# Sample attention scores two steps ahead in two PSUM banks, transposes behind the scores

### What does this kernel compute?

```python
def moba_sample(q, k, v, cache_k, cache_v, page_table):
    ...
        k_full = cache_k[page_table[:, :c * ppb]].astype(f32).reshape(DB, c, MOBA_BLOCK, H, Dh)
        kmean = jnp.mean(k_full, axis=2)
        gate = jnp.einsum('bthd,bjhd->bhtj', qf, kmean)
        _, sel = lax.top_k(gate, n_sel)
    ...
    l_new = jnp.where(causal, jnp.einsum('bthd,bshd->bhts', qf, k.astype(f32)), -jnp.inf)
    parts.append((l_new, v, 'bhts,bshd->bthd'))
    probs = jax.nn.softmax(jnp.concatenate([lp for lp, _, _ in parts], axis=-1) * scale, axis=-1)
    ...
    for pr, (_, vals, spec) in zip(jnp.split(probs, cuts, axis=-1), parts):
        out = out + jnp.einsum(spec, pr, vals.astype(f32))
```

### What was edited?

From step 4 on the scores of step i + 2 are computed behind the value products of step i, in bank 6 or 7 by turns. The transposes of step i + 1 come right behind these scores instead of at the start of step i + 1, and their copy on ScalarE comes ahead of the exponential of step i + 2. The value products share bank 5 with the transposes, so the transposes of a step wait until the value products of the step before have been copied out. The lowest value and the gate sum follow the scores. The transpose of a finished pair's output (out_turn) goes to a score bank.

```diff
@@ -253,6 +253,26 @@
 LAST_CHUNK = max(i for i, part in CHUNK_AT)
 
 
+AHEAD_FROM = 4
+
+
+def scores_in(i):
+
+    if i < AHEAD_FROM:
+        return (i + 1,)
+    return tuple(n for n in ((i + 1, i + 2) if i == AHEAD_FROM else (i + 2,)) if n < STEPS)
+
+
+def scores_bank(i):
+
+    return 6 + i % 2
+
+
+def turned_early(i):
+
+    return AHEAD_FROM + 1 < i < STEPS
+
+
 def fill_behind(i):
 
     return next(f for f in range(FILLS) if fill_step(f) - RING >= i)
@@ -513,6 +533,10 @@
 
             return ps[:, bank, 0:HP * LATE_T].rearrange("p (a n) -> p a n", a=HP)
 
+        def rows_bank(p):
+
+            return scores_bank(PER * (p + 1) + 12) if p < PAIRS - 1 else 5
+
         def cols_of(c):
 
             return slice(SEQ, T) if c is None else slice(c * C, (c + 1) * C)
@@ -1057,20 +1081,22 @@
                 if i == 0:
                     e.wait_ge(sa_q, 4)
                     e.wait_ge(qks_done, 2)
-                else:
-                    e.wait_ge(sa_ex, i)
-                    e.wait_ge(sa_gs, i)
+                elif i > 1:
+                    e.wait_ge(sa_ex, i - 1)
+                    e.wait_ge(sa_gs, i - 1)
+                if i > PER and i % PER == 14:
+                    e.wait_ge(sa_oo, i // PER + 1)
                 if j == 0:
                     for s in range(2):
                         for hp in range(HP):
-                            m_ = e.matmul(ps[32 * hp:32 * hp + 32, 7, 0:NS], qbd[:, (2 * p + s) * HP + hp, :], qks[:, HP + hp, :],
+                            m_ = e.matmul(ps[32 * hp:32 * hp + 32, scores_bank(i), 0:NS], qbd[:, (2 * p + s) * HP + hp, :], qks[:, HP + hp, :],
                                           start=(s == 0), stop=(s == 1))
                 else:
                     f = step_fill(i)
                     e.wait_ge(kv_fill[slot_of(f)], 64 * nth_fill(f))
                     for s in range(2):
                         for hp in range(HP):
-                            m_ = e.matmul(ps[32 * hp:32 * hp + 32, 7, 0:BLK], qbd[:, (2 * p + s) * HP + hp, :],
+                            m_ = e.matmul(ps[32 * hp:32 * hp + 32, scores_bank(i), 0:BLK], qbd[:, (2 * p + s) * HP + hp, :],
                                           kvring[slot_of(f)][:, 2 * s:2 * s + 2, hp * PAGE:(hp + 1) * PAGE],
                                           start=(s == 0), stop=(s == 1))
                 m_.then_inc(sa_lg, 1)
@@ -1079,7 +1105,7 @@
 
                 e.wait_ge(sa_ex, i + 1)
                 if i:
-                    e.wait_ge(sa_tc, i)
+                    e.wait_ge(sa_oe, i)
                 if i % PER == 0:
                     t_ = e.transpose(ps[0:NS, 5, 0:P], pe_[i % 2][:, 0:NS], ident)
                 else:
@@ -1090,28 +1116,28 @@
             def pv_step(i):
 
                 e.wait_ge(sa_tc, i + 1)
-                if i:
-                    e.wait_ge(sa_oe, i)
-                if i > PER and i % PER == 12:
-                    e.wait_ge(sa_oo, i // PER + 1)
                 if i % PER == 0:
                     for s in range(2):
                         for hp in range(HP):
-                            m_ = e.matmul(ps[32 * hp:32 * hp + 32, 6, 0:P], pT[i % 2][0:NS, 2 * s, 32 * hp:32 * hp + 32],
+                            m_ = e.matmul(ps[32 * hp:32 * hp + 32, 5, 0:P], pT[i % 2][0:NS, 2 * s, 32 * hp:32 * hp + 32],
                                           vsm[0:NS, hp * P:(hp + 1) * P], start=(s == 0), stop=(s == 1))
                 else:
                     f = step_fill(i)
                     for k in range(4):
                         for hp in range(HP):
-                            m_ = e.matmul(ps[32 * hp:32 * hp + 32, 6, 0:P], pT[i % 2][:, k, 32 * hp:32 * hp + 32],
+                            m_ = e.matmul(ps[32 * hp:32 * hp + 32, 5, 0:P], pT[i % 2][:, k, 32 * hp:32 * hp + 32],
                                           kvring[slot_of(f)][:, k, WA + hp * P:WA + (hp + 1) * P], start=(k == 0), stop=(k == 3))
                 m_.then_inc(sa_pv, 1)
 
             def out_turn(p):
 
                 e.wait_ge(sa_ob, p + 1)
-                e.wait_ge(sa_oe, min(STEPS, PER * (p + 1) + 12))
-                e.transpose(ps[:, 6 - p // (PAIRS - 1), 0:P], acc[0], ident).then_inc(sa_ot, 1)
+                if p < PAIRS - 1:
+                    e.wait_ge(sa_ex, PER * (p + 1) + 13)
+                    e.wait_ge(sa_gs, PER * (p + 1) + 13)
+                else:
+                    e.wait_ge(sa_oe, STEPS)
+                e.transpose(ps[:, rows_bank(p), 0:P], acc[0], ident).then_inc(sa_ot, 1)
 
             def chunk_stage(n):
 
@@ -1216,7 +1242,7 @@
 
             qk_step(0)
             for i in range(STEPS):
-                if i:
+                if i and not turned_early(i):
                     turn_step(i)
                 chunk_stage(CHUNK_AT.get((i, 0)))
                 end_work(i, 0)
@@ -1225,8 +1251,10 @@
                 if i == 0:
                     turn_step(i)
                 pv_step(i)
-                if i + 1 < STEPS:
-                    qk_step(i + 1)
+                for n in scores_in(i):
+                    qk_step(n)
+                if turned_early(i + 1):
+                    turn_step(i + 1)
                 chunk_stage(CHUNK_AT.get((i, 2)))
                 end_work(i, 2)
                 if i > PER and i % PER == 11:
@@ -1423,7 +1451,7 @@
                 e.wait_ge(sa_lo, i + 1)
                 if i >= 2:
                     e.wait_ge(sa_tp, i - 1)
-                e.activation(pe_[i % 2][:, 0:w], ps[:, 7, 0:w], ACT.Exp, bias=low[p % 2][:, j:j + 1], scale=-1.0,
+                e.activation(pe_[i % 2][:, 0:w], ps[:, scores_bank(i), 0:w], ACT.Exp, bias=low[p % 2][:, j:j + 1], scale=-1.0,
                              accum_out=esum[p % 2][:, j:j + 1]).then_inc(sa_ex, 1)
 
             def o_out(i):
@@ -1431,7 +1459,7 @@
                 if i >= OPS:
                     e.wait_ge(own["acc"], i - OPS + 1)
                 e.wait_ge(sa_pv, i + 1)
-                e.activation(op[:, i % OPS, :], ps[:, 6, 0:P], ACT.Copy).then_inc(sa_oe, 1)
+                e.activation(op[:, i % OPS, :], ps[:, 5, 0:P], ACT.Copy).then_inc(sa_oe, 1)
 
             def weights(p):
 
@@ -1529,15 +1557,18 @@
 
             exp_step(0)
             for i in range(STEPS):
-                pt_out(i)
+                if not turned_early(i):
+                    pt_out(i)
                 attention(UNIT_AT.get((i - 1, 3)))
                 chunk_copies(CHUNK_AT.get((i, 0)))
                 end_work(i, 0)
                 chunk_copies(CHUNK_AT.get((i, 1)))
                 attention(UNIT_AT.get((i, 1)))
                 o_out(i)
-                if i + 1 < STEPS:
-                    exp_step(i + 1)
+                if turned_early(i + 1):
+                    pt_out(i + 1)
+                for n in scores_in(i):
+                    exp_step(n)
                 chunk_copies(CHUNK_AT.get((i, 2)))
                 end_work(i, 2)
                 chunk_copies(CHUNK_AT.get((i, 3)))
@@ -2044,11 +2075,11 @@
                 p, j = i // PER, i % PER
                 e.wait_ge(sa_lg, i + 1)
                 if j == 0:
-                    d = ps[:, 7, 0:NS]
+                    d = ps[:, scores_bank(i), 0:NS]
                     e.tensor_tensor(d, d, cst[:, CV["newm"] + p * NS:CV["newm"] + (p + 1) * NS], ALU.add).then_inc(sa_gs, 1)
                     e.wait_ge(sa_gs, i + 1)
                 else:
-                    d = ps[:, 7, 0:BLK]
+                    d = ps[:, scores_bank(i), 0:BLK]
                 e.tensor_reduce(low[p % 2][:, j:j + 1], d, AX.X, ALU.min).then_inc(sa_lo, 1)
 
             def gate_step(i):
@@ -2056,7 +2087,7 @@
                 p, j = i // PER, i % PER
                 if j:
                     e.wait_ge(sa_ex, i + 1)
-                    e.tensor_reduce(gsum[p % 2][:, j - 1:j], ps[:, 7, 0:BLK], AX.X, ALU.add).then_inc(sa_gs, 1)
+                    e.tensor_reduce(gsum[p % 2][:, j - 1:j], ps[:, scores_bank(i), 0:BLK], AX.X, ALU.add).then_inc(sa_gs, 1)
 
             def compare(p):
 
@@ -2120,7 +2151,7 @@
                     for s in range(2):
                         b = 2 * p + s
                         i = e.tensor_copy(oa[r, :, SEQ + b * DT:SEQ + (b + 1) * DT],
-                                          ps[r, 6 - p // (PAIRS - 1), 0:P].rearrange("p (a n) -> p a n", a=HP)[:, :, 16 * s + 8 * half:16 * s + 8 * half + 8])
+                                          ps[r, rows_bank(p), 0:P].rearrange("p (a n) -> p a n", a=HP)[:, :, 16 * s + 8 * half:16 * s + 8 * half + 8])
                 i.then_inc(sa_oo, 1)
 
             def chunk_out(n):
@@ -2266,13 +2297,13 @@
                 end_work(i, 0)
                 att_first(UNIT_AT.get((i, 1)))
                 chunk_out(CHUNK_AT.get((i, 1)))
-                if i + 1 < STEPS:
-                    low_step(i + 1)
+                for n in scores_in(i):
+                    low_step(n)
                 att_second(UNIT_AT.get((i, 1)))
                 chunk_out(CHUNK_AT.get((i, 2)))
```

(4 more changed lines are left out.)

### What does the profiler show before the change?

One profiled execution on the slowest core, in us unless ns is written; L12 is line 12 of the kernel. 1 busy time (PEld: TensorE's weight loads), 2 busy tenths in 40 slices (PEclk: granted clock), 3 DMA queues, 4 the chain that ended last, 5 costly groups with the idle time before them and its releaser, 6 DMA issues. The chain is left out here.

```text
span 1273.1 us, 33392 instructions
## 1 busy us (share of the span) xinstructions
PE 1198.2 (94%) x14384; PEld 1094.0 (86%) x14384; DVE 699.3 (55%) x1089; ACT 412.6 (32%) x776; POOL 424.5 (33%) x300
## 2 busy tenths in 40 slices
PE   6999998998989898988889999999999999999997
PEld 6998997676766676656779999999999999999997
DVE  6467797354555553585593224247787877740003
ACT  5142331432333333323542122334333333341210
POOL 3343354011101110110252423635555555564440
PEclk9999998999999999999989999999999999999999
DMA  5222144989798898789712212312222222222222
GB/s 217 100 98 73 67 135 163 411 331 361 299 340 335 306 338 323 289 288 394 312 66 80 84 38 95 121 45 84 83 84 83 84 83 83 96 92 91 69 82 75
DMA packets 58853, 216.30 MB, mean 170 GB/s; under 512 B 6673, under 2 KB 9106, under 8 KB 57938
## 3 DMA queue, kind: packets, MB, share of 16 engines
q1 hardware_dynamic: 58706, 214.17, 46.0%
HBM read 207.78 MB, written 6.37 MB: 168 GB/s over the span
## 5 line engine op out<-in xcount | busy, mean ns | idle before, releaser
L703 PE MATMUL ps<-buffer_at 128*128 128x288 f32 (+2 forms) x5760 | 776.3, 297 | 6.2 <-DVE buffer_at L2299 5.2
L703 PEld LDWEIGHTS ps<-buffer_at 128*128 128x128 f32 x5760 | 769.6, 190 | 13.1 <-POOL buffer_at L1640 6.9
L1640 POOL TENSOR_TENSOR buffer_at<-buffer_at 128x1024 fp32r<-128x1024 f32 (+1 forms) x118 | 315.2, 2676 | 398.8 <-ACT buffer_at L1332 398.2
L1332 ACT ACTIVATE buffer_at<-buffer_at 128x1024 fp32r<-128x1024 f32 (+1 forms) x118 | 129.2, 1100 | 361.4 <-PE ps L703 266.5
L1692 POOL TENSOR_TENSOR buffer_at<-buffer_at 128x256 f32<-128x256 f32 x45 | 40.3, 925 | 321.1 <-DVE buffer_at L1949 321.1
L2052 DVE TENSOR_REDUCE buffer_at<-ps 128x1 f32<-128x256 f32 (+1 forms) x68 | 28.0, 412 | 104.0 <-PE ps L1073 103.8
L1106 PE MATMUL ps<-buffer_at 128*32 128x128 f32 x2048 | 71.0, 276 | 9.3 <-issue 6.0
L2356 DVE SCALAR_TENSOR_TENSOR buffer_at<-buffer_at 128x592 f32<-128x592 f32 x44 | 70.9, 1611 | 15.3 <-ACT buffer_at L1610 15.3
L1073 PE MATMUL ps<-buffer_at 128*32 128x256 f32 x1024 | 69.3, 383 | 2.1 <-issue 2.1
L1106 PEld LDWEIGHTS ps<-buffer_at 128*32 128x32 f32 x2048 | 52.5, 109 | 18.4 <-issue 11.4
L1426 ACT ACTIVATE buffer_at<-ps,buffer_at 128x256 f32<-128x256 f32 (+1 forms) x68 | 31.6, 464 | 81.8 <-DVE buffer_at L2052 81.5
(11 more groups left out here) (259 smaller groups left out, 1318.2 us busy)
## 6 DMA issues: line engine op xcount, KB each, us to landing
buffer_at<-in_kvcache SPq DMA_DIRECT2D x256, 512.0 KB, 6.2
buffer_at<-in_w_up SPq DMA_DIRECT2D x44, 512.0 KB, 3.4
buffer_at<-in_w_in SPq DMA_DIRECT2D x42, 512.0 KB, 3.5
buffer_at<-in_w_down SPq DMA_DIRECT2D x16, 704.0 KB, 4.0
buffer_at<-in_w_br SPq DMA_DIRECT2D x8, 512.0 KB, 3.4
buffer_at<-in_w_o SPq DMA_DIRECT2D x8, 512.0 KB, 3.7
buffer_at<-in_xin SPq DMA_DIRECT2D x4, 576.0 KB, 6.9
buffer_at<-in_xin SPq DMA_DIRECT2D x1, 2304.0 KB, 10.3
```

The costliest lines, as they stand in the source:

```text
L703: ins = e.matmul(out, lhs, rhs[:, cols], start=(start and i == 0), stop=(stop and i == 2))
L1332: e.activation(hi[:, :, :], raw, ACT.Copy).then_inc(w_hi, 1)
L1640: e.tensor_tensor(lo[:, :, :], raw, hi[:, :, :], ALU.subtract).then_inc(w_lo, 1)
```

### What were the times without the change?

| what | value |
|---|---|
| time, median of three runs | 1278.67 us |
| the profiled execution: its time | 1274.91 us |
| the profiled execution: span in the profile | 1273.1 us |
| TensorE matmul busy | 1198.2 us (94%) |
| VectorE busy | 699.3 us (55%) |
| ScalarE busy | 412.6 us (32%) |
| score matmuls, line 1073 | 69.3 us in 1024 |
| value products, line 1106 | 71.0 us in 2048 |
| cache transfers | 256 of 512 KB, 6.2 us to landing (median) |
| most that the DMA moved in one of 40 slices of the span | 411 GB/s |

### What was predicted before the run?

TensorE's in-order stream was taken to bound the 68 sample attention steps. Of 14 us of waits, 5 and 3 us stay won and some 2 to 3 are lost: about 6 us faster, 1272.5 us, range 1264 to 1280.

### Faster or slower?

New time over old: 1.0061, so slower.

The changed kernel takes 1285.55 us (median of 7 runs, 1281.74 to 1291.37), the kernel before 1278.69 us beside it (7 runs, 1272.66 to 1280.99). The ratio is 1.0061 with a 95% interval of 1.0039 to 1.0084: slower by about 8 us.

A forecast was written before the change was run, and what follows sets the result against it.

The forecast's parts named there:

- two waits of TensorE that go: In the sample attention steps, TensorE's waits ahead of transposes (10.9 us, 19 places) and value products (3.3 us, 4 places) should go.
- The waits that should go: TensorE's waits for the exponential and for the copy of the transposes, 14 us together in the sample attention steps.
- a wait taken out is time won: Removed TensorE idle time in the sample attention steps counts as gain, less what comes back: 8 minus 2, about 6 us.
- the old wait return in half of the 19 places: Where an attention or recurrence stage follows, the transposes' wait returns under another line; 5 us of the gain stay there.
- The mechanism of that return: Behind transposes, hand-over and the copy of the transposes on ScalarE, exponential and recurrence copy begin 0.58 us later.
- The cache blocks: Scores need their block one step earlier, with one ring slot less ahead; strongest way to a slower kernel, 1284 us.
- 14 fills at 1.3 us: Some 14 already late cache fills hold the scores about 1.3 us each; with more delayed recurrence copies, 1284 us.
- what is won in the stretch reaches the end: TensorE stays the bound behind the stretch from about 208 to 640 us, so its gain should reach the kernel's end.

### Why was the prediction wrong?

The forecast was 1272.5 us, 6 us faster; measured were 1285.55 us, 0.61% slower. The main cause of the loss is that the early transposes wait for the copy of the value products, with which they share a PSUM bank: 10.3 us of TensorE's time in 13 places, none before. In 9 of the places, with 8.5 of the 10.3 us, that copy stands in ScalarE's stream behind the exponentials of the prompt attention, which wait for VectorE. With that copy put ahead of these exponentials the wait fell to 1.4 us, and the kernel took 1281.55 us; with the copy of the transposes moved back as well, 1278.37 us. In the mean of ten runs each these two took 1282.1 and 1281.1 us, and the kernel with only the copy of the transposes moved back 1287.0 us, so the order of the one copy is worth 5 to 6 us of a loss of some 8. With the transposes at their old place and the scores still two steps ahead it took 1278.27 us, level with the kernel before within the noise.

Point by point:

- **The step that failed first: the added wait.** The prediction counted two waits of TensorE that go, 10.9 us of transposes for the exponential and 3.3 us of value products for the copy of the transposes, and had no term for the one that the shared bank adds. The diff shows it: the transposes of a step wait for the copy of the value products of the step before. The products end about 1 us ahead of the transposes, with the scores between, which looks enough for a copy of 0.27 us. But what counts is when ScalarE comes to that copy in its stream, and in 9 of the 13 places two exponentials of the prompt attention stand ahead of it.
- **The waits that should go did go**: 10.9 us fell to 0.5 us, and 3.3 us to none.
- **The step that kept the gain away: that a wait taken out is time won.** The prediction let the old wait return in half of the 19 places, as 5 us. In the changed kernel 9.4 us returned: a level of the recurrence is a product, a copy by ScalarE and a second product, and the waits of recurrence products for such copies grew by 5.4 and 4.0 us. With the transposes put back they grew by 5.5 us. Exponential and recurrence copy are made one behind the other by ScalarE, and TensorE needs both, first one, then the other. In one step, from the scores to the second recurrence product, it took 2.56 us before and 2.46 us with scores two steps ahead and the transposes in their old place. The waiting had covered a second chain that ended 0.4 us later.
- **The mechanism of that return was named wrongly.** The prediction put it down to the copy of the transposes, which delays the exponential by 0.58 us. With that copy moved back behind the recurrence copies the wait of the second product was 7.3 us instead of 8.1. What holds this product is the place of the recurrence copy behind the exponential: with the transposes back between the two recurrence products the waits for such copies were still 5.8 and 2.4 us (8.1 and 4.0 in the changed kernel), and with the recurrence copy put ahead of the exponential as well 2.7 us and none.
- **The cache blocks**: the prediction took cache blocks that come too late for scores a step sooner for the strongest way to a slower kernel, at 1284 us. Its working does not come out: 14 fills at 1.3 us would be 18 us and not 5, and no row shows the 1.3 us. Measured in the changed kernel were 2.3 us in 4 places. In the kernel before, the need for the block a step sooner, put in alone, made 2.8 us of waits and 0.21% (0.00 to 0.42), 2.7 us of the 8; the medians are 4.9 us apart. So it is a part of the loss of uncertain size.
- **That what is won in the stretch reaches the end** was right as to losses: idle time grew by 7.6 us there, the span by 6.9 us. As to gains it did not hold in the one trace where waits fell: with the transposes put back and the recurrence copy ahead of the exponential the waits of the stretch were 40.7 us against 45.1 us before, and the kernel took 1277.57 us, level with the kernel before.

Where these 4.4 us went, the trace of that run shows in part. TensorE's granted clock is 0.93 between 400 and 450 us and 0.97 between 500 and 550 us, where the kernel before has 1.00: some 5 us by 0.07 × 50 and 0.03 × 50, an estimate from one execution each. Over all runs the difference is smaller: a mean granted clock of 0.985 in its 12 runs against 0.987 of the kernel before beside them, which would be 2 us of 1278, an estimate.

Open: how much of the loss goes through the clock. The trace of the changed kernel has 0.97 in two stretches of 50 us, some 3 us by 0.03 × 100, an estimate; but such falls stand also in traces of kernels that are level with the one before, and no run changed the clock by itself. The growth of 2.8 us in the first recurrence product's waits for VectorE was not followed up. Nor was another place for the value products tried: all eight banks are in use in these steps, and the Trainium skill, page "PSUM — Partial Sum Buffer", section "PSUM bank collisions raise a hardware error", asks that accesses be kept apart by bank and quadrant, "not by address", so other columns of the same bank would not free the transposes. No run here shows that rule.

### What carries over to other kernels?

Before a wait is counted as won, look at what stands next in the waiting engine's stream and when its input is ready: if that comes from the same engine a copy later, the wait may only change its line. When two results come to share a buffer, the price is not the time of the copy that frees it, here 0.27 us, but the time until the copying engine comes to it, behind all that stands ahead in its stream; here TensorE waited for it up to 1.87 us.

### What did the runs show of the hardware?

Behind a single wait of 1.87 us of the changed kernel, ahead of the early transposes, TensorE's granted clock fell: in the 3 us with that wait it was busy for 1.13 us, and the next two stretches of 3 us ran at 0.69 and 0.74 of full speed, some 1.7 us lost by an estimate from these figures. The profile of the kernel before shows 1.00 in every 50 us between 250 and 600 us, that of the changed kernel 0.97 in two of these seven. Ahead of the second fall no single wait was over 1.41 us: TensorE was busy for 2.07 and 1.25 us in two stretches of 3 us from 505 us on, and the clock was 0.53 from 511 to 514 us. The Trainium skill, page "TensorE: Matmul & The Clock Gate", section "A second HAM failure mode: psum-queue depth-cycling", says of another kernel that frequent short idle times between groups of products made the clock swing between its two levels; the trace agrees in the second fall, while ahead of the first stood one longer wait. Another wait of 1.69 us, at 418 us, was followed by a clock of 1.00, and so was one of 1.68 us in the kernel before, at 548 us, with TensorE busy for 1.36 of 3 us. So a wait of this length does not always bring it down.
